# RWKV-7 hybrid block on eight cores: the first chunk's keys and solve inside the projection, another order in the chunk loop

**Trace summary.** How to read it: one execution, slowest core, us unless ns; L and a number is a source line. 1 busy time by engine, 2 the same in 40 slices (tenths; PEclk the granted TensorE clock), 3 DMA queues, 4 the chain that set the end, 5 groups by cost and what they waited for, 6 DMA issues and landing times. The chain is left out here.

```text
span 834.5 us, 14046 instructions; the slowest of 8 cores (815.2 to 834.5 us)
## 1 busy us (share of the span) xinstructions
PE 686.8 (82%) x5986; PEld 581.3 (70%) x5986; DVE 432.2 (52%) x520; ACT 327.5 (39%) x446; POOL 200.7 (24%) x319
## 2 busy tenths in 40 slices
PE   3899999999999653689888798988883676799995
PEld 2788797888888542578777677877772455588873
DVE  2322220246555465567675757663134763688884
ACT  4614121112310247454355445342012453586662
POOL 3722314223312006333360624514100000000000
PEclk8798799999999867699999999999587888899997
DMA  7331113211200240000300300030210992579990
GB/s 241 118 89 51 59 43 82 70 51 57 70 25 1 65 139 9 11 9 8 110 12 10 98 19 9 11 106 10 56 52 1 291 333 82 201 257 331 338 331 28
DMA packets 34080, 80.98 MB, mean 97 GB/s; under 512 B 20433, under 2 KB 21474, under 8 KB 27234
## 3 DMA queue, kind: packets, MB, share of 16 engines
q1 hardware_dynamic: 34018, 80.09, 30.4%
HBM read 78.50 MB, written 1.57 MB: 96 GB/s over the span
## 5 line engine op out<-in xcount | busy, mean ns | idle before, releaser
L389 PE MATMUL proj_bank<-proj_h_hi,proj_w_hi 128*128 128x512 f32 (+2 forms) x344 | 130.7, 380 | 6.7 <-POOL proj_w_lo L496 4.0
L389 PE MATMUL proj_bank<-proj_h_lo,proj_w_hi 128*128 128x512 f32 (+2 forms) x344 | 128.4, 373 | 0.0
L389 PE MATMUL proj_bank<-proj_h_hi,proj_w_lo 128*128 128x512 f32 (+2 forms) x344 | 128.0, 372 | 0.0
L1961 DVE TENSOR_TENSOR tail_w_lo<-ring,tail_w_hi 128x2048 fp32r<-128x2048 f32 x45 | 102.6, 2291 | 32.7 <-ACT tail_w_hi L1878 32.7
L496 POOL TENSOR_TENSOR proj_w_lo<-proj_w,proj_w_hi 128x1024 fp32r<-128x1024 f32 x27 | 67.8, 2513 | 161.9 <-ACT proj_w_hi L412 161.9
L1878 ACT CAST tail_w_hi<-ring 128x2048 fp32r<-128x2048 f32 x45 | 85.5, 1909 | 40.0 <-DMA ring<-in_units 23.9
L412 ACT CAST proj_w_hi<-proj_w 128x1024 fp32r<-128x1024 f32 x27 | 28.3, 1050 | 144.3 <-PE proj_bank L389 144.3
L1364 POOL TENSOR_TENSOR rwkv_outer<-rwkv_small 64x14 f32<-64x14 f32 (+6 forms) x112 | 34.0, 304 | 200.9 <-issue 124.5
L389 PEld LDWEIGHTS proj_bank<-proj_h_hi,proj_w_hi 128*128 128x128 f32 x344 | 68.2, 198 | 18.6 <-POOL proj_w_lo L496 4.8
L389 PEld LDWEIGHTS proj_bank<-proj_h_hi,proj_w_lo 128*128 128x128 f32 x344 | 68.3, 199 | 11.0
L389 PEld LDWEIGHTS proj_bank<-proj_h_lo,proj_w_hi 128*128 128x128 f32 x344 | 68.4, 199 | 10.5 <-issue 0.2
(11 more groups left out here) (319 smaller groups left out, 1477.7 us busy)
## 6 DMA issues: line engine op xcount, KB each, us to landing
ring<-in_units SPq DMA_DIRECT2D x53, 1024.0 KB, 12.3
proj_w<-in_w_in SPq DMA_DIRECT2D x27, 512.0 KB, 3.3
z_rwkv<-in_x SPq DMA_DIRECT2D x8, 512.0 KB, 11.1
raw_blocks<-rwkv_gm SPq DMA_DIRECT2D x64, 8.0 KB, 1.5
rwkv_gm<-solved_blocks SPq DMA_DIRECT2D x64, 8.0 KB, 2.0
consts<-in_consts SPq DMA_DIRECT2D x1, 576.0 KB, 3.4
rwkv_gm<-in_mem SPq DMA_DIRECT2D x1, 512.0 KB, 4.9
rwkv_qp<-in_mem SPq DMA_DIRECT2D x1, 512.0 KB, 6.3
```

The lines of the kernel that those rows point to most:

```text
L389: mm = nc.tensor.matmul(bank[:, u, h, 0:width], a[:, u, kt, :], b[:, kt, cols], start=(kt == 0 and m == 0), stop=(kt == KD - 1 and m == 2))
L1961: tt(w_lo[:, u, :], ring.unit(dve, n, UNIT)[:, 0, :], w_hi[:, u, :].bitcast(F32), ALU.subtract).then_inc(w_split, 1)
```

**Timings so far.**

| | us |
|---|---|
| median of three runs | 836.7 (835.19 to 839.73) |
| the profiled execution | 836.29 |
| its span, slowest core (4) | 834.5 |
| spans of the eight cores | 815.2 to 834.5 |
| TensorE busy on core 4 | 686.8 (82% of the span) |
| DVE busy | 432.2 (52%) |
| ACT busy | 327.5 (39%) |
| POOL busy | 200.7 (24%) |

**Task.**

```python
h = rms_norm(x, norm_mix_g);  z = h @ w_in           # GLA columns, then RWKV columns
# rwkv7_mixer
z = z + (token_shift(z) - z) * mu
r, k, v, w_lo, a_lo, g_lo = _split(z, RWKV_COLS)
w_raw = -softplus(-(w0 + tanh(w_lo) @ w2)) - 0.5;  w = exp(-exp(w_raw))
a = sigmoid(a0 + a_lo @ a2);  g = sigmoid(g_lo) @ g2
kk = k * k_k;  kk = kk / max(sqrt(sum(kk * kk)), 1e-12)      # per head
k = k * (1.0 + (a - 1.0) * k_a)
# per head, one token after another:
sa = S a_t;  S = S diag(w_t) + sa b_t^T + v_t k_t^T;  y_t = S r_t    # a = -kk, b = kk * a
y = layer_norm_per_head(y) + bonus;  y = y * g
```

**Modification.**

- **Order of the projection.** Own tiles are placed behind named whole tiles: gla_q and gla_g as before but for g3, r0 to r3 and g_lo0 behind v0, v1, v2, v3, v3. Nothing is added or removed.
- **Halved weights.** Rounding (ACT) and remainder (POOL) are done in two halves of a tile; TensorE waits for the first half ahead of the tile and for the second in its middle.
- **Mixing.** ACT makes `here * (1 - mu)` (one activation, scale `k.stay`), DVE then `past * mu + that`; DVE's subtraction goes.
- **First keys in the projection.** Chunk 0's keys, its grams, spread, solve and gather, and chunk 1's keys, are hung between the tiles k3 to g_lo0. POOL solves chunk 0 ahead of the last tile's remainder. PSUM banks and some SBUF room are shared for that. The v of chunks 0 and 1 are turned at the start of the RWKV block.
- **Memory products a chunk later**: those of c-1 in core(c), the last four in `finish` and `close`; the memory's norm moves into core(0).
- **Order in a chunk**: key norms straight behind the grams, sqrt ahead of the loras on ACT (a Tanh table load more per chunk), one reciprocal at level 0's start of the queue and the other at the head of level 1, v turned in level 1, cumsum at its end, the unit keys in the stretch behind.
- **px copy** by ACT in one instruction, behind the last add of level 1; POOL has only solves and merges.

The diff, cut to its core:

```diff
-        [(STATE_TILES[n], True)] + [(OWN_TILES[m], False) for m in range(len(OWN_TILES)) if m == n]]
+OWN_BEHIND = ("gla_lo0", "gla_k0", "gla_k1", "gla_v0", "gla_v1", "gla_v3", "v0", "v1", "v2", "v3", "v3")
...
+KT_HALVES = (slice(0, KD // 2), slice(KD // 2, KD))
...
+                    elif at == amid("v0"):
+                        pe.wait_ge(normed, 3)
+                        pe.wait_ge(t.loaded, 64)
+                        keys.key_norms(0)
+                        keys.logits(0)
+                    elif at == end_of("v0"):
+                        keys.cumsum(0)
+                    elif at == end_of("v1"):
+                        keys.gram_n(0)
+                        keys.gram(0, 0)
+                    elif at == end_of("r1"):
+                        keys.gram(0, 1)
+                        keys.gram(0, 2)
+                    elif at == amid("v2"):
+                        keys.gram(0, 3)
+                        keys.turn_keys(0)
+                    elif at == end_of("v2"):
+                        keys.key_norms(1)
+                        keys.logits(1)
+                    elif at == amid("v3"):
+                        keys.cumsum(1)
+                    elif at == end_of("g_lo0"):
+                        keys.turn_keys(1)
...
-                    pe.wait_ge(w_split, n + 1)
...
+                            if h == 0 and kt % (KD // 2) == 0:
+                                pe.wait_ge(w_split, 2 * n + 1 + kt // (KD // 2))
...
-                    nc.scalar.copy(w_hi[:, n % 2], w[:, n % RAW]).then_inc(w_rounded, 1)
+                    for ks in KT_HALVES:
+                        nc.scalar.copy(w_hi[:, n % 2, ks], w[:, n % RAW, ks]).then_inc(w_rounded, 1)
...
+                        nc.scalar.activation(delta, here, ACT.Copy, scale=k.stay[:, mu:mu + 1]).then_inc(stayed, 1)
...
-                for n in range(2, n_w):
+                for n in range(2, n_w - 1):
                     rest_w(n)
+                solve(nc, pool, t, 0)
+                rest_w(n_w - 1)
+                merges(nc, pool, k, t, 0)
...
-                    nc.vector.tensor_tensor(delta, past, here, ALU.subtract).then_inc(chain, 1)
-                    dve.wait_ge(chain, links + 1)
-                    nc.vector.scalar_tensor_tensor(out=out, in0=delta, scalar=mu, in1=here, op0=ALU.mult,
-                                                   op1=ALU.add).then_inc(chain, 1)
+                    dve.wait_ge(stayed, links + 1)
+                    nc.vector.scalar_tensor_tensor(out=out, in0=past, scalar=mu, in1=delta, op0=ALU.mult,
+                                                   op1=ALU.add).then_inc(mixed, 1)
...
-def over_chunks(prepare, grams, core, finish, close):
-    prepare(0)
-    grams(0)
-    prepare(1)
+def over_chunks(core):
...
     def removal(c):
         pe.wait_ge(t.core_dve, at(CORE_DVE, f"left{LEVELS[-1]}_b", c))
-        pe.wait_ge(t.core_pool, at(CORE_POOL, "last_b", c))
-        act_prep(c, "keep_k")
-        pe.wait_ge(memory.by_dve, done_by(MEM_DVE, f"added{c}_1"))
+        pe.wait_ge(t.core_act, at(CORE_ACT, "last", c))
+        keys.act_prep(c, "keep_k")
+        pe.wait_ge(memory.by_dve, done_by(MEM_DVE, f"added{c - 1}_1" if c else f"gain{MC - 1}"))
...
             if lv == 0:
-                memory.product(pe, c, 0, 0)
+                if c:
+                    memory.product(pe, c - 1, 0, 0)
+                else:
+                    memory.norm_tensor(pe, 0)
             elif lv == 1:
-                memory.product(pe, c, 0, 1)
+                if nxt is not None:
+                    keys.turn_v(nxt)
+                if c:
+                    memory.product(pe, c - 1, 0, 1)
...
+                act.wait_ge(t.core_dve, at(CORE_DVE, f"left{LEVELS[-2]}_b", c))
+                if c >= 2:
+                    act.wait_ge(t.fin_pe, at(FIN_PE, "removed", c - 2))
+                copy(t.px[c % 2][HALVES[1], :, :], t.p[c % HELD][HALVES[1], :, :]).then_inc(t.core_act, 1)
...
+            if lv == 1:
+                if c == 0:
+                    memory.norm_gain(dve, 0)
+                if nxt is not None:
+                    keys.norms(nxt)
+                if prev is not None:
+                    leave(prev)
...
+                    for stage in (keys.unit_keys, keys.keys, keys.key_products):
+                        stage(nxt)
```

**Estimate beforehand.** TensorE bounds the projection; later it waits between dependent steps. 834.5 +17.4 -43.6 -8.8 -13.7 +4.8 = 790.6, plus 3 for the slowest core and 1.8 outside the span: 795.4, forecast 795 us, range 775 to 818.

**Outcome.** Change in run time: -4.8%.

The changed kernel took 797.0 us, the median of four runs (794.4 to 798.1), beside 836.0 us of the kernel before in the same session: a ratio of 0.952, with a 95% interval from 0.948 to 0.956. The profiled execution took 797.6 us; its slowest core is now core 2, with a span of 795.9. 795 had been forecast, between 775 and 818. In some executions the cores of one die have a lower clock and the time is some per cent longer; the ratios and their intervals here leave such executions out, the medians beside them don't.

The account below looks back on a forecast made before the run.

Parts of the forecast that it names:

- the 3 that were kept for the slowest core: Whole span: 3 us added (0 to 13), since the slowest core counts and six of eight lose clock somewhere.
- 1. Projection: Up to the chunk block's start: 285.4 to 302.8 us (+17.4), with early keys added and a new 5.7 stall.
- 2. First hu: Block start to first hu copy: 89.6 to 46 us (-43.6), as early keys, grams and solve leave it.
- 3. Steady periods: Five chunk periods, 182.6 before: -8.8 us, from one reciprocal of 1.75 a chunk leaving DVE's stretch; other terms cancel.
- 4. The last two periods: Sixth to last hu, 66.0 before: -13.7 us, a px wait of 4.7 and half clock costing 9.0 both go.
- 5. Close: Finish and close, 21.2 before: +4.8 us for the last chunk's four memory products, bounds 2 and 8.
- 6. Tail: After close: 189.7 us, unchanged, with ring units still landing ahead of it.
- B: Rival, at the end: another core's clock falls, 9 to 13 us come back, 806 us; chance 0.20.
- C: Rival, projection: it stretches further, stall at 12, block start near 310, 803 us; chance 0.12.
- D: Rival, loop: all TensorE's waits vanish, -24 instead of -8.8 us, 780 us; chance 0.10.
- T: Rival, chunk loop: the fourth ACT table load is on the path, 1.28 a chunk, +7, 802 us; chance 0.04.
- E: Rival, loop: longer idles at the turned keys bring half clock in every chunk, 840 us and more; chance 0.04.

Follow-up runs that it names:

- run 3: Changed kernel with all early keys, grams and the first solve behind the projection's last tile instead of between its tiles: 822.9 us, ratio 0.985 to the kernel before.
- run 5: Changed kernel with weights rounded and split by whole tiles, one instruction each, instead of halves: 810.0 us, ratio 0.963 to the kernel before.
- run 6: Changed kernel with mixing on DVE alone, the subtraction back and ACT's activation left out: 803.0 us, ratio 0.957 to the kernel before.
- run 7: Changed kernel with ACT's px copy behind the exponentials of level 2 instead of ahead of them: ratio 0.947 to the kernel before.
- run 1: Kernel before with only the px copy moved from POOL to ACT, behind the last add of level 1: 830.4 us, ratio 0.993.
- run 2: Changed kernel with the px copy back on POOL, behind the next chunk's solve and merges: 816.8 us, ratio 0.978 to the kernel before.
- run 4: Changed kernel with POOL's solve of chunk 0 ahead of the last two tiles' remainders instead of the last alone: 793.1 us, ratio 0.949 to the kernel before.
- run 9: Changed kernel with one more ACT table load per chunk, a one-column square root behind the loras: 802.3 us, ratio 0.956 to the kernel before.
- 8: run 7's kernel with the Exp table loaded early by a one-column exponential in level 1: median 795.5 us beside 838.9 for the kernel before, no interval.
- 10: Changed kernel with the last chunk's third memory product behind the variances' matmul in close instead of ahead of it: ratio 0.951 to the kernel before.

**Why the prediction was right, and which steps of it weren't.**

The sum came out 2 us beside the measured time, but partly because errors went against each other. On the slowest core, in the order of the prediction: block start +1.4, first hu -1.7, steady periods +2.8, last two periods +1.8, close +5.2, tail -4.3, together +5.2 against the 3 that were kept for the slowest core. The slowest core is another one than the core walked, which itself came to 782.4 and not 790.6. By the change of each stage's mean over the cores the errors are -2.1, -2.5, +3.1, +3.5, +3.0 and -2.2, together +2.8. So the first two steps and the tail paid for most of what steps 3 to 5 missed, and that they did is luck.

**1. Projection.** Right in its mechanism, and on cores 2 and 6 close to the microsecond: the solve from 281 to 293 (280.4 to 293.9), the stall of 5.7 (7.1), the block start at 302.8 (304.2). Behind the stall g_lo0 took 5.35 us on core 2 from its first to its last matmul, where an own tile took 2.8: 2.5 more, as priced. The other six cores have the same stall, but their solve starts at 270.5 to 274.8 and their block at 294.4 to 298.7; in the mean the stage grew by 15.3 and not 17.4. Run 3 takes it apart. Its tiles, with no keys between them, take 240.1 from first to last matmul, 7.5 less than the 247.6 before, where 4.0 had been priced. The keys and the stall then add 23.4 (263.5), where 15.3 + 5.7 + 2.5 = 23.5 had been priced. The terms of wrong size are the two small ones: once the keys stand between the tiles, halves are worth 9.2 (run 5) and mixing on ACT 3.4 (run 6). Mixing was costed at nothing, by an idle DVE ahead of a drain; but the change fills that idle time with chunk 0's keys. I had only asked what the activation would cost on ACT, and not what DVE's pass would cost once the same change takes its cover away.

**2. First hu.** 46 forecast, 44.9 in the mean. Early keys are the largest part of the gain (run 3, 24 us).

**3. Steady periods.** -8.8 forecast, -6.0 measured from core 4 to core 2, -5.7 in the mean. The step that failed is that TensorE's wait for the decayed keys would fall to 0.5 a chunk once a reciprocal left DVE's stretch. It stayed at 2.4 on core 2 and 2.2 in the mean, more than the 1.8 before, as ACT took DVE's place at the end of it. The sentence that failed with it is that the px copy is worth nothing here, as it lies where ACT has been idle: moved behind the exponentials it gives 7.3 us in five periods (run 7). In the old order that sentence is true (run 1); with DVE's stretch shortened it isn't. I had looked at ACT's idle time before the change and not asked what ACT's next instruction would be late for. That the change didn't do worse is due to the two other waits of the earlier trace rows, which I had let cancel with small terms and which went altogether; that is read from the lists of waits, no run puts one of them back.

**4. The last two periods.** -13.7 forecast, -11.9 measured (-10.2 in the mean), and only in part for the reason given. The step that failed is that the half clock of 9.0 us goes with the px wait. Run 1 took the wait away alone and kept the low clock in the last period on most cores; it gave 3.4 of the mean, and 6 us of the time. In the new order the same copy decides more: put back on POOL (run 2) it costs 9.4 of this stage's mean, the wait of about 5.2 and 4 more. So the copy and the new order bring the 10.2 together, and which edit of the order keeps the clock up isn't shown. No wait for the gather came, where up to 1 had been allowed. In the changed kernel six cores still need 27.3 or more for the last period, and core 7, with full clock, 23.5:

```profile
538.40:561.90 23.50, 21.04 (x352) 1.00 0.29 94
```

**5. Close.** +4.8 forecast, +10.0 measured from core 4 to core 2, +7.8 in the mean. Here the size was off, by the clock: with a mean of 0.80 the same stage took 29.4 to 29.7 (+5.2, cores of run 2 and core 4 of run 4), and with 0.71 it took 34.3. I had priced products at full clock in a stage whose clock had been 0.82 before.

**6. Tail.** The tail was to be unchanged. In the mean it is 2.2 shorter; on both sides the cores differ by more than that (177.6 to 186.9 before, 178.5 to 183.9 after).

Of the rivals, B is in part what happened: the clock of the last period falls on six cores without a px wait, but 10 of 14 us came all the same. C didn't happen: the block start stayed short of 310. D is refused by the wait that stayed. T has more in it than its chance of 0.04: the changed kernel's own fourth load wasn't taken out, but one more costs 1.0 a chunk (run 9). E is refused: clocks of 0.91 to 0.95 in the steady periods, against 0.93 to 0.97 before, ate a part of the gain and no more.

**What to carry to other kernels.**

Cover has an owner: before an edit is costed at nothing because an engine is idle there, ask what else the same change puts into that idle time (mixing, the px copy), and what the engine's next instruction is late for. Work moved to where the bound engine has its long run of matmuls pays most, even where it adds to that engine's work; its own waits then sit in other queues, where the place of one instruction in an in-order queue (a solve ahead of one weight remainder or of two) decides over several us. And with a time set by the slowest of eight cores, judge an edit by the mean or median of the cores' stages too, beside stages that it doesn't touch; four edits here (runs 4, 7, 8 and 10) are none of them told from the changed kernel by the time alone, and give 12 us together.

**What the runs showed of the hardware.**

The granted clock isn't a property of the program alone: in one execution, with the same instructions, one core ran five chunk periods at 1.00 and another at 0.88, 157.1 against 180.1 us. A period of the last chunk ran at 0.69 with no wait above 1.5 us of TensorE in it (run 1), so a low clock isn't always behind a long wait. Nor is the sum of the waits a measure of it: on core 3 of run 2 they add up to 11.1 us where the changed kernel has 12.5, with a clock of 0.81 for 0.91 and 17.6 us more for the five periods. A copy of 0.6 us a chunk stood beside 1.5 a chunk (run 7). A table load of ACT took 1.28 us in every row shown, and what followed began 0.01 behind it.
